# The scan stage's weights: high halves made on ScalarE at each move of a projection, low halves alone on GpSimd

## The chip, the cores and the metric

The kernel runs on one core of one Trainium2 chip. The metric is the device time of one execution in microseconds (us), from the first to the last instruction with what lies around them. Each execution is timed alone; the time of the kernel before is the median of three runs.

A core has a matrix engine (TensorE, in the profile PE for its matmuls and PEld for its weight loads), VectorE (DVE), ScalarE (ACT), GpSimd (POOL) and SyncE (SP), which only issues DMAs here. Each engine runs its own list of instructions in order and waits on semaphores, which are counters that other instructions raise when they end. A wait holds up everything behind it on its engine.

## The reference, cut to what matters

The program is one inference step of a two-layer decoder, for a prompt of 1024 tokens and 8 single-token samples that share the weights: 1032 token columns in all. The second layer holds the stage that the change touches, a Mamba-2 block:

```
proj = h @ w_in                       # 1024 -> 2048 (z) + 3072 (x, B, C) + 32 (dt)
xbc  = silu(causal_dwconv(xbc, w) + conv_b)
# per group of 8 heads, chunks of 128 tokens, state S (64 x 128 per head):
y_diag = (C B^T * decay) @ (x * dt)
y_off  = C @ S_in * exp(a_cs)
S      = exp(a_end) * S + B^T @ (x * dt * to_end)
y  = (y_diag + y_off + d_skip * x) * silu(z)
y  = y * rsqrt(mean(y*y over the group's 512 channels) + eps) * norm_w
out = y @ w_out
```

There are 4 groups and 8 chunks in each. The samples have one step of the same recurrence, each with a state of its own.

## The kernel before, in words

Everything is fp32, but a product is made of three matmuls on split operands: an operand is written as a high half (`fp32r`) and a low half (what the rounding left), and `three` multiplies high by high, high by low and low by high. So each block of weights has to be split before TensorE can use it. A block, here called a unit, is 128 x 1024 weights (512 KB). SP loads it into one of two slots of `w_raw`; its high half goes to `w_hi`, its low half to `w_lo` in the same slot.

Four kinds of semaphore pass a slot round. `w_loaded[s]` says that the raw weights have landed. `w_used[s]` says that TensorE is done with the slot's previous unit: `take` waits for the new unit's `w_split` and hands back a mark that the first matmul of the new unit raises for the other slot (`mark`, `project_part`, L762). `w_split[s]` says that both halves are there, and lets SP load again.

In the kernel before, GpSimd makes both halves of every unit from the first mixer on: `split` (L641) waits for `w_loaded` and `w_used` and calls `split_to`, whose L627 adds zero to the raw weights (the high half) and whose L630 subtracts the high half from the raw weights (the low half). In the opening stage, which makes keys and values of the memory, ScalarE makes the high halves by a plain copy (`w_hi_half`) and VectorE the low ones.

The scan stage lies between about 1205 and 2135 us. Its units are, in order: dt, B and C of group 0, then for each group four units of x, four of z, B and C of the next group (not in the last group), and four of the output projection. A unit's eight k steps of nine matmuls take TensorE about 11.4 us. The x units and the first z unit run one after another; ScalarE moves each result out of PSUM and starts its convolution (`conv_in`), VectorE adds three taps (L2150), ScalarE applies SiLU (`conv_finish`).

The other three z units are cut up and used as filling between the pieces of the chunk loop (`fills`, `fill`): TensorE takes the second z unit in chunk 0, the third in chunk 3, the fourth in chunk 6. In each chunk ScalarE prepares the decay matrix of the next chunk (`decays`: eight Relu of 128 columns, L1657, then one Exp, L1660) and copies B (`b_natural`), VectorE multiplies the two (`decay_cb`, L2217 and L2218) and then adds up `y_nat` (L2265), which TensorE turns in `chunk_out` (L1221). GpSimd updates the samples' states (`sample`, L695 to L703) between its splits. When a z unit is finished, ScalarE moves its result (`z_in`, L1705): after chunk 2 and after chunk 5. After chunk 5 it also applies SiLU to two z tiles (L1732).

At a group's end VectorE multiplies by silu(z) (L2286) and sums the squares (L2310, L2313), TensorE sums them over channels (`token_sums`, L802), ScalarE takes the root, TensorE spreads the scale (L811), and VectorE and ScalarE make `o_hi` and `o_lo` (L2317) for the output projection (L787).

Nothing is planned by a cost model: each engine's order is the order in which its block of the source is written, and the semaphores alone set the times. The SiLU, Exp and Sqrt tables of ScalarE are loaded by an instruction that the compiler puts right ahead of the activation that needs them.

## Time and profile before

| | us |
|---|---|
| median of 3 runs | 2497.88 (2495.99 to 2498.31) |
| the profiled execution | 2494.27 |
| its span, first to last instruction | 2492.5 |

| engine | busy us | share of the span | instructions |
|---|---|---|---|
| PE | 2302.7 | 92% | 14815 |
| PEld | 2215.2 | 89% | 14815 |
| DVE | 1251.9 | 50% | 1925 |
| POOL | 864.6 | 35% | 448 |
| ACT | 659.3 | 26% | 1155 |

The chain of work that ended last is 77% PE, 11% DVE, 5% ACT, 3% DMA, 2% POOL. A share of busy time is a mean over all stages; what an engine's work is worth has to be read at the places where TensorE waits.

### The profile page before, as it was taken

How to read it: one execution, taken by the hardware profiler on the slowest of the kernel's cores; microseconds unless marked ns; L12 is line 12 of the kernel's file. 1: busy time of each engine (PE TensorE's matmuls, PEld its weight loads, DVE VectorE, ACT ScalarE, POOL GpSimd, SP SyncE). 2: the span in 40 equal slices, each digit the busy share in tenths (PEclk: the TensorE clock that was granted, in tenths of full speed). 3: DMA queues.
4: the chain of work that ended last, by engine and by line, in shares of the span. 5: the costliest groups of instructions: out<-in, count | busy, mean ns of one | idle time of the engine just before them, and what ended most of it. 6: DMA issues, size and time to landing. Idle time of an engine off the chain costs nothing.

```text
span 2492.5 us, 35310 instructions
## 1 busy us (share of the span) xinstructions
PE 2302.7 (92%) x14815; PEld 2215.2 (89%) x14815; DVE 1251.9 (50%) x1925; ACT 659.3 (26%) x1155; POOL 864.6 (35%) x448
## 2 busy tenths in 40 slices
PE   8989999999999979998779999999999996899986
PEld 8989999999999978997779899889989985889976
DVE  5644543322333254445626753863675485454454
ACT  5511100000000033222342442342244233232223
POOL 0044443343434323332124524433453442333320
PEclk9999999999999989999889999999999997899998
DMA  8621111111111114333012322421331231143321
GB/s 248 210 85 43 45 46 42 51 42 50 42 50 42 51 28 160 113 112 104 26 54 78 108 72 56 126 63 57 81 111 61 59 105 53 34 150 112 123 94 68
DMA packets 256633, 202.99 MB, mean 81 GB/s; under 512 B 7453, under 2 KB 239597, under 8 KB 255439
## 3 DMA queue, kind: packets, MB, share of 16 engines
q1 hardware_dynamic: 206296, 128.81, 17.9%
q10 hardware_dynamic: 50207, 72.35, 8.9%
q8 instruction: 93, 1.52, 0.3%
q14 instruction: 37, 0.30, 0.0%
HBM read 180.68 MB, written 21.14 MB: 81 GB/s over the span
## 4 chain that ended last, share of the span: by engine, by line
PE 77%; DVE 11%; ACT 5%; DMA 3%; issue 2%; POOL 2%; ACTq 0%; DVEq 0%; SPq 0%; POOLq 0%
PE acc L762 43%; PE acc L787 13%; PE acc L981 5%; PE acc L1063 2%; PE acc L879 1%; PE M L1044 1%; PE acc L1206 1%; PE acc L811 1%; PE M L802 1%; PE acc L1030 1%; DVE o_lo L2317 1%; DMA w_raw<-in_w_xa_k 1%; DVE sq_sum L1908 1%; POOL w_hi L627 1%; PE acc L932 1%
## 5 line engine op out<-in xcount | busy, mean ns | idle before, releaser
L627 POOL TENSOR_TENSOR w_hi<-w_raw,zero 128x1024 fp32r<-128x1024 f32 x153 | 298.0, 1948 | 1378.3 <-PE acc L762 851.8
L762 PE MATMUL acc<-h_hi,w_hi 128*128 128x344 f32 x2520 | 568.8, 334 | 30.9 <-POOL w_lo L630 20.4
L762 PE MATMUL acc<-h_lo,w_hi 128*128 128x344 f32 x2520 | 541.3, 324 | 0.0
L762 PE MATMUL acc<-h_hi,w_lo 128*128 128x344 f32 x2520 | 539.0, 323 | 0.0
L762 PEld LDWEIGHTS acc<-h_hi,w_hi 128*128 128x128 f32 x2520 | 425.5, 191 | 55.3 <-issue 31.6
L762 PEld LDWEIGHTS acc<-h_lo,w_hi 128*128 128x128 f32 x2520 | 431.6, 191 | 0.0
L762 PEld LDWEIGHTS acc<-h_hi,w_lo 128*128 128x128 f32 x2520 | 427.1, 191 | 0.0
L630 POOL TENSOR_TENSOR w_lo<-w_raw,w_hi 128x1024 fp32r<-128x1024 f32 x153 | 405.5, 2651 | 12.0
L1898 DVE TENSOR_TENSOR x<-acc,x 128x1032 f32<-128x1032 f32 x160 | 196.8, 1232 | 327.5 <-PE acc L787 254.7
L2150 DVE SCALAR_TENSOR_TENSOR xb<-raw,prm,xb 128x1024 f32<-128x1024 f32 x48 | 99.2, 2067 | 104.0 <-ACT xb L1630 102.8
L1657 ACT ACTIVATE dec<-dec,acs_p 128x128 f32<-128x128 f32 x256 | 78.1, 388 | 55.5 <-DMA dec<-acs_rows 55.5
L787 PE MATMUL acc<-o_hi,w_hi 128*128 128x344 f32 x384 | 82.2, 322 | 10.1 <-DVE o_lo L2317 8.7
L787 PE MATMUL acc<-y_hi,w_hi 128*128 128x344 f32 x384 | 82.3, 323 | 5.0 <-DVE y_lo L2032 5.0
L879 PE MATMUL acc<-m_hi,w_hi 128*128 128x256 f32 x256 | 75.4, 295 | 10.4 <-DVE w_lo L1841 9.2
L787 PE MATMUL acc<-y_hi,w_lo 128*128 128x344 f32 x384 | 82.6, 324 | 0.0
L787 PE MATMUL acc<-y_lo,w_hi 128*128 128x344 f32 x384 | 82.3, 323 | 0.0
L787 PE MATMUL acc<-o_lo,w_hi 128*128 128x344 f32 x384 | 82.0, 322 | 0.0
L787 PE MATMUL acc<-o_hi,w_lo 128*128 128x344 f32 x384 | 81.9, 322 | 0.0
L1533 ACT ACTIVATE prob<-M,mx 128x256 f32<-128x256 f32 x64 | 30.4, 475 | 185.6 <-DVE mx L2073 148.8
L2008 DVE TENSOR_TENSOR cv<-acc,c_sb 128x1032 f32<-128x1032 f32 x8 | 9.9, 1233 | 129.8 <-PE acc L762 129.8
L787 PEld LDWEIGHTS acc<-o_hi,w_hi 128*128 128x128 f32 x384 | 64.5, 189 | 11.7 <-issue 7.2
L879 PE MATMUL acc<-m_hi,w_lo 128*128 128x256 f32 x256 | 72.4, 283 | 0.0
(307 smaller groups left out, 3752.9 us busy)
## 6 DMA issues: line engine op xcount, KB each, us to landing
w_raw<-in_w_in_even SPq DMA_DIRECT2D x48, 512.0 KB, 3.8
w_raw<-in_w_in_odd SPq DMA_DIRECT2D x41, 512.0 KB, 4.0
cache<-in_cache_mem_k ACTq DMA_DIRECT2D x16, 1024.0 KB, 6.7
cache<-in_cache_mem_v ACTq DMA_DIRECT2D x16, 1024.0 KB, 5.1
dec<-acs_rows ACTq DMA_DIRECT2D x32, 512.0 KB, 4.8
w_raw<-in_w_xa_k SPq DMA_DIRECT2D x16, 512.0 KB, 5.3
w_raw<-in_w_xa_v SPq DMA_DIRECT2D x16, 512.0 KB, 4.3
w_raw<-in_w_out_even SPq DMA_DIRECT2D x16, 512.0 KB, 3.6
```

What stands on the lines that cost most here:

```text
L627: pool.tensor_tensor(hi, raw_ap, zcol.to_broadcast([P, width]), ALU.add).then_inc(w_hi_done, 1)
L630: pool.tensor_tensor(lo, raw_ap, hi.bitcast(F32), ALU.subtract).then_inc(done, 1)
L762: ins = pe.matmul(acc[a][:, n * 512:n * 512 + CH], wt[:, s, w], mv[:, k, n * CH:(n + 1) * CH], start=(k == 0 and j == 0), stop=(k == KT - ...
L787: ins = pe.matmul(acc[a][:, n * 512:n * 512 + CH], wt[:, s, at:at + P], mv[:, k, n * CH:(n + 1) * CH], start=(k == 0 and q == 0), stop=(k ...
L802: ins = pe.matmul(into[0:rows, i:i + 1], src[:, i * P:i * P + rows], one, start=True, stop=True)
L879: ins = pe.matmul(acc[s][:, 1024:1024 + NM], wt[:, s, w], mv[:, k, :], start=(k == 0 and j == 0), stop=(k == KT - 1 and j == 2))
L981: ins = pe.matmul(acc[a][:, n * 512:n * 512 + CH], wt[:, s, w:w + P], mv[:, k, n * CH:(n + 1) * CH], start=(k == 0 and q == 0), stop=(k == ...
L1063: ins = pe.matmul(mixed, a[:, 1, at:at + P], b[:, m, :], start=(m == 0 and j == 0), stop=(m == 1 and j == 2))
L1533: act.activation(prob[:, i % 2, :], MS[i % 2][:, 0:NM], ACT.Exp, bias=mx[:, i:i + 1], scale=-1.0, accum_out=rsum[:, i:i + 1]).then_inc(exp ...
L1657: ins = act.activation(dec[m % 3][:, e, :], dec[m % 3][:, e, :], ACT.Relu, scale=-1.0, bias=acs_p[:, c, h:h + 1])
L1898: dve.tensor_tensor(t3(x[:, m, :]), a3(a), t3(x[:, m, :]), ALU.add).then_inc(moved[a], 1)
L2150: ins = dve.scalar_tensor_tensor(out=dst[:, 0:TP], in0=raw[:, k:k + TP], scalar=sw[:, k, src:src + 1], in1=dst[:, 0:TP], op0=ALU.mult, op1 ...
```

## The change

From the third unit of the scan stage on, ScalarE makes the high half of each unit (`w_hi_scan`) and GpSimd only the low half (`scan_low`). ScalarE's copy has the same two waits that GpSimd's first instruction had, `w_loaded` and `w_used`, and stands at fixed places in ScalarE's list: behind the first half of each convolution, behind each move of a z unit, and, between two groups, behind each of the three decay matrices. These are 55 units. The first two units of the stage and all other stages stay as they are. Some semaphores are merged besides (`table_r` and `m_hi_ready` into `set_up`, `a_ready` into `dt_step`), with the counts waited for raised to match.

```diff
+            scan_units = [0]
+
+            def scan_low(count=1):
+
+                for _ in range(count):
+                    s, _ = t.unit()
+                    scan_units[0] += 1
+                    pool.wait_ge(scan_hi_done, scan_units[0])
+                    pool.tensor_tensor(w_lo[:, s, :], w_raw[:, s, :], w_hi[:, s, :].bitcast(F32), ALU.subtract).then_inc(w_split[s], 1)
...
-            split(3)
+            split(2)
+            scan_low()
...
-                split(6)
+                scan_low(6)
                 sample(0)
-                split()
+                scan_low()
...
-                split(4 if last else 5)
+                scan_low(4 if last else 5)
...
+            unit_at = [32 + 22 + 42 + 16 + 2]
+
+            def w_hi_scan():
+
+                s, n = unit_at[0] % 2, unit_at[0] // 2 + 1
+                unit_at[0] += 1
+                act.wait_ge(w_loaded[s], 16 * n)
+                act.wait_ge(w_used[s], n)
+                copy(w_hi[:, s, :], w_raw[:, s, :], scan_hi_done)
+
+            w_hi_scan()
...
             conv_tile(0, bc[:, 1, :], 20, 2)
+            w_hi_scan()
             sample_finish(bc, 1)
...
-                conv_tile(1, xb[:, 0, :], XT * g, 6 * g + 3)
+                conv_in(1, 6 * g + 3, xb[:, 0, :], XT * g)
+                w_hi_scan()
+                conv_finish(xb[:, 0, :], XT * g, 6 * g + 3)
...
                 z_in(0, 1, ACT.Silu)
+                w_hi_scan()
...
                     if c == 2:
                         z_in(1, 0, ACT.Copy)
+                        w_hi_scan()
                     if c == 5:
                         z_in(2, 0, ACT.Copy)
+                        w_hi_scan()
                         for i in (1, 2):
...
                 z_in(3, 0, ACT.Silu)
+                if not last:
+                    w_hi_scan()
...
                     conv_in(1, 6 * g + 7, bc[:, 0, :], 17 + g)
+                    w_hi_scan()
                 root(M1, g + 4, XT * P)
...
-                    for c in range(3):
-                        decays(g + 1, c)
+                    w_hi_scan()
+                    decays(g + 1, 0)
+                    w_hi_scan()
+                    decays(g + 1, 1)
+                    w_hi_scan()
+                    decays(g + 1, 2)
+                    w_hi_scan()
+                else:
+                    for _ in range(3):
+                        w_hi_scan()
```

How the lists of instructions move at three places. Line numbers of the changed kernel are higher by 10 to 32 for the same statement.

ScalarE, between chunk 5 and chunk 6 of group 1, before. `zb<-acc` is the move of the third z unit, `zb<-zb` the two SiLU, `dec` the decay matrix of chunk 7, `b_nat` the copy of B.

```order
L1705 ACTIVATE zb<-acc 128x1032 [waits result]
L1732 ACT_TABLE_LOAD
L1732 ACTIVATE zb<-zb 128x1032
L1732 ACTIVATE zb<-zb 128x1032 [waits moved0]
L1657 ACTIVATE dec_123<-dec_123,acs_p 128x128 [waits d_loaded0]
L1657 ACTIVATE dec_123<-dec_123,acs_p 128x128 x7
L1660 ACT_TABLE_LOAD
L1660 ACTIVATE dec_123<-dec_123 128x1024 [waits clamped]
L1300 ACTIVATE b_nat<-M 128x128 [waits s_done,cb_done]
```

And in the changed kernel:

```order
L1728 ACTIVATE zb<-acc 128x1032 [waits result]
L1310 ACTIVATE w_hi<-w_raw 128x1024 [waits w_used1,w_loaded1]
L1762 ACT_TABLE_LOAD
L1762 ACTIVATE zb<-zb 128x1032
L1762 ACTIVATE zb<-zb 128x1032 [waits moved0]
L1678 ACTIVATE dec_123<-dec_123,acs_p 128x128 [waits d_loaded0]
L1678 ACTIVATE dec_123<-dec_123,acs_p 128x128 x7
L1681 ACT_TABLE_LOAD
L1681 ACTIVATE dec_123<-dec_123 128x1024 [waits clamped]
L1310 ACTIVATE b_nat<-M 128x128 [waits s_done,cb_done]
```

One instruction has come in, and with it a wait on `w_used1`; the table load, both SiLU, the decay matrix of chunk 7 and the copy of B stand behind it. Between chunk 2 and chunk 3 the same instruction comes in between the move of the second z unit and the decay matrix of chunk 4.

ScalarE, at the end of group 1, before: the squares, the first half of B's convolution for the next group, the root.

```order
L1745 ACTIVATE t_sq<-xb 128x1032 [waits t_added,yz_ready] x3
L1300 ACTIVATE raw<-acc 128x1032 [waits kept,tapped,result]
L1630 ACTIVATE bc<-raw,prm 128x1024 [waits moved1]
L1300 ACTIVATE s_keep<-raw 128x11
L1305 ACT_TABLE_LOAD
L1305 ACTIVATE sd<-M,cst 128x8 [waits summed]
L1306 ACTIVATE sd<-M,cst 8x1
```

And in the changed kernel:

```order
L1777 ACTIVATE t_sq<-xb 128x1032 [waits t_added,yz_ready] x3
L1310 ACTIVATE raw<-acc 128x1032 [waits kept,tapped,result]
L1651 ACTIVATE bc<-raw,prm 128x1024 [waits moved1]
L1310 ACTIVATE s_keep<-raw 128x11
L1310 ACTIVATE w_hi<-w_raw 128x1024 [waits w_used1,w_loaded1]
L1315 ACT_TABLE_LOAD
L1315 ACTIVATE sd<-M,cst 128x8 [waits summed]
L1316 ACTIVATE sd<-M,cst 8x1
```

The root and its table load now stand behind a wait for `w_used1`, which TensorE raises only after its `token_sums`.

GpSimd, around the sample 0 of group 0, before:

```order
L627 TENSOR_TENSOR w_hi<-w_raw,zero 128x1024 [waits w_used0,w_loaded0]
L630 TENSOR_TENSOR w_lo<-w_raw,w_hi 128x1024 [waits w_hi_done]
L695 TENSOR_TENSOR st<-st,dab 128x512 [waits dab_ready,st_loaded0]
L700 TENSOR_TENSOR bx<-bcs,xd 128x512 [waits xd_ready,st_read,bc_loaded0]
L703 TENSOR_TENSOR st<-st,bx 128x512 [waits st_part]
L627 TENSOR_TENSOR w_hi<-w_raw,zero 128x1024 [waits w_used1,w_loaded1]
L630 TENSOR_TENSOR w_lo<-w_raw,w_hi 128x1024 [waits w_hi_done]
```

And in the changed kernel:

```order
L656 TENSOR_TENSOR w_lo<-w_raw,w_hi 128x1024 [waits scan_hi_done] x7
L705 TENSOR_TENSOR st<-st,dab 128x512 [waits dab_ready,st_loaded0]
L710 TENSOR_TENSOR bx<-bcs,xd 128x512 [waits xd_ready,st_read,bc_loaded0]
L713 TENSOR_TENSOR st<-st,bx 128x512 [waits st_part]
L656 TENSOR_TENSOR w_lo<-w_raw,w_hi 128x1024 [waits scan_hi_done]
```

GpSimd has one instruction for a unit where it had two, in the same places among the samples, and waits for ScalarE's copy instead of for the slot.

## Rows read from the trace of the kernel before

**Rows 1.** Windows: length; busy PE, PEld, DVE, ACT, POOL; clock; DMA. Scan stage, chunks 6.

```profile
1205.00:2135.00 930.00, 851.77 (x5367) 805.31 (x5367) 552.26 (x898) 330.47 (x561) 368.69 (x208) 0.95 0.26 74
1414.00:1420.00 6.00, 5.61 (x38) 5.13 (x38) 4.29 (x16) 0.00 (x0) 3.51 (x3) 1.00 0.15 44
1631.00:1637.00 6.00, 6.00 (x27) 4.96 (x27) 3.82 (x15) 0.00 (x0) 2.73 (x3) 0.72 0.17 46
```

**Rows 2.** Waits of PE in 1205 to 2135: total us, times, longest.

```profile
PE M L802 <- DVE t_sum L2313: 21.3, 4, 10.9
PE M L1221 <- DVE y_nat L2265: 11.7, 8, 2.0
...
PE acc L787 <- DVE o_lo L2317: 8.7, 3, 4.9
```

**Rows 3.** GpSimd's instructions on `w_raw`: ns min/median/max.

```profile
L627 POOL TENSOR_TENSOR w_hi<-w_raw,zero x153: 1892/1895/2695, 131.1 to 2429.2; 128x1024 fp32r<-128x1024 f32 x153
L630 POOL TENSOR_TENSOR w_lo<-w_raw,w_hi x153: 2339/2415/3502, 133.5 to 2431.2; 128x1024 fp32r<-128x1024 f32 x153
```

**Rows 4.** ScalarE's high halves in the opening stage, by line and form: busy, mean ns.

```profile
L1300 ACT ACTIVATE w_hi<-w_raw 128x1024 fp32r<-128x1024 f32 x32 | 33.9, 1061 | 32.0 <-DMA w_raw<-in_w_xa_k 13.1 <-PE acc L879 12.1 <-DMA w_raw<-in_w_xa_v 6.2
```

**Rows 5.** Timeline, chunks 5 and 6 of group 1: start us, us, instruction [idle before].

```profile
1621.80 2.02 ACT L1732 ACTIVATE zb<-zb 128x1032 f32<-128x1032 f32 x2
1622.36 1.90 POOL L627 TENSOR_TENSOR w_hi<-w_raw,zero 128x1024 fp32r<-128x1024 f32 x1 [6.91 <-PE acc L762]
...
1628.78 0.30 DVE L2217 TENSOR_TENSOR M<-M,table 128x128 f32<-128x128 f32 x1 [3.97 <-ACT b_nat L1300]
...
1630.99 0.44 PE L1221 MATMUL M<-table,y_nat 128*128 128x128 f32 x2 [2.04 <-DVE y_nat L2265]
```

**Rows 6.** Timeline, chunks 2 to 4 of group 1.

```profile
1592.29 1.03 ACT L1705 ACTIVATE zb<-acc 128x1032 f32<-128x1032 f32 x1 [2.71 <-PE acc L762]
...
1595.19 1.89 POOL L627 TENSOR_TENSOR w_hi<-w_raw,zero 128x1024 fp32r<-128x1024 f32 x1 [6.89 <-PE acc L762]
1596.65 0.26 ACT L1300 ACTIVATE b_nat<-M 128x128 f32<-128x128 f32 x1
1597.56 0.28 DVE L2217 TENSOR_TENSOR M<-M,table 128x128 f32<-128x128 f32 x1
...
1600.21 0.49 PE L1221 MATMUL M<-table,y_nat 128*128 128x128 f32 x3
...
1610.23 0.66 PE L1221 MATMUL M<-table,y_nat 128*128 128x128 f32 x4 [0.91 <-DVE y_nat L2265]
```

**Rows 7.** Timeline, chunk 0 of group 1.

```profile
1569.16 1.89 POOL L627 TENSOR_TENSOR w_hi<-w_raw,zero 128x1024 fp32r<-128x1024 f32 x1 [2.34 <-PE acc L762]
1570.48 1.12 DVE L2261 TENSOR_TENSOR S<-S,cdec 128x512 f32<-128x512 f32 x1
...
1574.18 0.60 PE L1221 MATMUL M<-table,y_nat 128*128 128x128 f32 x4
```

**Rows 8.** Timeline, end of group 1, from the last chunk to the spread of the scale.

```profile
1644.91 0.19 DVE L2277 TENSOR_TENSOR xb<-xb,dsk 128x32 f32<-128x32 f32 x1
1645.11 1.89 POOL L627 TENSOR_TENSOR w_hi<-w_raw,zero 128x1024 fp32r<-128x1024 f32 x1 [8.92 <-PE acc L762]
1645.14 1.91 DVE L2278 TENSOR_TENSOR xb<-xb,yss 128x32 f32<-128x32 f32 x1
...
1659.61 3.70 PE L802 MATMUL M<-cst,t_sum 128*128 128x1 f32 x18 [3.46 <-DVE t_sum L2313]
1660.51 1.28 ACT L1305 ACT_TABLE_LOAD   x1
...
1667.46 0.72 PE L811 MATMUL acc<-table,rstd 128*128 128x128 f32 x5
```

**Rows 9.** Timeline, output projection of group 3.

```profile
2103.89 2.92 DVE L2317 TENSOR_TENSOR o_lo<-xb,o_hi 128x1032 fp32r<-128x1032 f32 x1
```

**Rows 10.** Timeline, start of group 0.

```profile
1300.93 0.59 PE L1227 MATMUL M<-table,bc 128*8 128x128 f32 x2 [11.60 <-ACT bc L1641]
```

More of the change, by code:

```diff
@@ L311, in build @@
         w_hi_done = sem("w_hi_done")
+        scan_hi_done = sem("scan_hi_done")
         w_split = [sem("w_split0"), sem("w_split1")]
@@ L413, in build @@
         t_sq_ready = sem("t_sq_ready")
-        table_r = sem("table_r")
+        set_up = sem("set_up")
         tables = sem("tables")
@@ L1315, in _ @@
             act.wait_ge(tables, 16)
-            copy(table[:, :], table_in[:, 0:C_INV], table_r)
-            copy(cst[:, :], table_in[:, C_INV:C_N], table_r)
+            copy(table[:, :], table_in[:, 0:C_INV], set_up)
+            copy(cst[:, :], table_in[:, C_INV:C_N], set_up)
             for i in range(MT):
                 act.wait_ge(mem_turned, i + 1)
-                copy(m_hi[:, :, i * P:(i + 1) * P], acc[i][:, 0:1024].rearrange("p (k m) -> p k m", k=KT), m_hi_ready)
+                copy(m_hi[:, :, i * P:(i + 1) * P], acc[i][:, 0:1024].rearrange("p (k m) -> p k m", k=KT), set_up)
             def w_hi_half(u):
@@ L1712, in ssm_group @@
                 for i, a in ((1, 0), (2, 1), (3, 0)):
-                    conv_tile(a, xb[:, i, :], XT * g + i, 6 * g + 3 + i)
+                    conv_in(a, 6 * g + 3 + i, xb[:, i, :], XT * g + i)
+                    w_hi_scan()
+                    conv_finish(xb[:, i, :], XT * g + i, 6 * g + 3 + i)
                 sample_finish(xb, 2 * g + 2)
@@ L1757, in ssm_group @@
                         decay_load(g + 1, c)
-                    conv_tile(0, bc[:, 1, :], 21 + g, 6 * g + 8)
+                    conv_in(0, 6 * g + 8, bc[:, 1, :], 21 + g)
+                    w_hi_scan()
+                    conv_finish(bc[:, 1, :], 21 + g, 6 * g + 8)
                     sample_finish(bc, 2 * g + 3)
-                    for c in range(3):
-                        decays(g + 1, c)
+                    w_hi_scan()
+                    decays(g + 1, 0)
+                    w_hi_scan()
+                    decays(g + 1, 1)
+                    w_hi_scan()
+                    decays(g + 1, 2)
+                    w_hi_scan()
+                else:
+                    for _ in range(3):
+                        w_hi_scan()
                 for m in range(KT):
@@ L1815, in _ @@
             for i in range(MT):
-                dve.wait_ge(m_hi_ready, i + 1)
+                dve.wait_ge(set_up, 2 + i + 1)
                 at = slice(i * P, (i + 1) * P)
```

18 lines of the change are left out of this document (8 added, 10 removed).

## The prediction

> **What bounds the kernel now.** I read the busy shares by stretch first. In the scan stage, 930 us long, TensorE is busy for 851.8 us, 92%, while ScalarE has 330.5 and GpSimd 368.7 us of work [rows 1]. Neither helper is short of time over the stage. What GpSimd's work can cost has to be read where TensorE waits, so the waits of TensorE come second: the largest are the sums of squares at the groups' ends (21.3 us in four) and the turning of `y_nat` in the chunk loop (11.7 us in eight) [rows 2]. The reader is to see that neither is a wait for weights. Third, the timelines around one wait of each kind, in group 1, whose pattern the other groups repeat.
>
> A GpSimd high half takes 1.90 us, a low half 2.42, each at the median [rows 3]; ScalarE's copy of the same size takes 1.06 us [rows 4]. A unit is needed some 11.4 us after its slot is freed, so 4.3 us of splitting is hidden already, and 3.5 us would be hidden as well. The 55 units take 55 x 1.9 = 104 us from GpSimd and put 55 x 1.06 = 58 us on ScalarE; in the sum neither counts. What counts is where ScalarE now has to wait, and which waits of VectorE on GpSimd go.
>
> **Where GpSimd's high half is in the way now.** At the end of group 1 a VectorE instruction on 32 columns takes 1.91 us, its neighbour of the same size 0.19; it starts 0.03 us after GpSimd's high half and ends with it [rows 8]. So the two engines shut each other out there. The Trainium skill, page "SBUF — State Buffer", section "SBUF: two separate sides", calls this an exclusive lock, taken by a VectorE instruction with two SBUF inputs or by a GpSimd one, and says that the loser "fully blocks"; by that rule, the trace agrees, ScalarE's copy blocks nobody.
>
> Group ends, groups 0 to 2. Without the high half the 32-column instruction takes 0.19 instead of 1.91 us: 1.7 us earlier. ScalarE makes its copy behind the move of the fourth z unit, from about 1645.3 to 1646.4, so the low half comes at 1646.5 in place of 1647.1 and gives back some 0.2 us. I take 1.5 us off each of three waits of 3.46 us [rows 8]: 4.5 us gained. Bounds: 0 if the low half now meets more VectorE work, and 3.46 x 3 = 10.4 us if the whole waits go. The cover: ScalarE's root now stands behind a copy that waits for TensorE's first matmul after the sums. By these rows (1.5 us earlier) that is at 1662.2, the copy ends at 1663.3, the Sqrt table (1.28 us [rows 8]) at 1664.5, the scale at about 1665.2. TensorE wants it when it has done two k steps, before at 1667.46 [rows 8], now 1666.0. It fits by 0.8 us; if that cover is gone, every microsecond counts three times.
>
> Last output projection. In group 3 an `o_lo` takes 2.92 us [rows 9], as it starts while GpSimd's high half runs. TensorE waits for `o_lo` three times, 8.7 us, of which the first wait, 4.9 us, is VectorE's own chain; the other two, 3.8 us [rows 2], stand behind the two collisions, with the high and then the low half. ScalarE now makes that copy only behind all four `o_hi`, so both are moved behind the chain. I take 3.6 us gained, the bounds 0 and 3.8. Behind it ScalarE's copies for the last two units wait for TensorE to begin the two units before them, up to 17 us later, and the squares of the next norm are queued behind. They catch up before the last tile; one `x` tile comes about 0.4 us late. Net 3.2 us gained.
>
> **Where ScalarE's copy waits.** The copy waits for `w_used`, which TensorE raises with the first matmul of the next unit. In the chunk loop this is not at once after the move.
>
> Chunk 6 (four times). The third z unit is moved, then the copy waits until TensorE takes the fourth. GpSimd's high half started there at 1622.36 [rows 5], so ScalarE's starts at about 1622.2 and ends at 1623.2. Now the SiLU table is loaded, 1.28 us, so that the first SiLU starts at 1624.5, where it started at 1621.80 [rows 5]: 2.7 us later. Behind it on ScalarE stand the second SiLU, the decay matrix of chunk 7 and the copy of B, and for these VectorE already waits 3.97 us, and TensorE, for VectorE, 2.04 us [rows 5]. Nothing is left to hide it: 4 x 2.7 = 10.8 us lost. Bounds: 0 (if something other than ScalarE ended the wait) and 4 x 3.0.
>
> Chunk 3 (four times). Move until 1593.32, copy from about 1595.0 to 1596.1, then the decay matrix of chunk 4 and B: 2.8 us later. B ended at 1596.91 and VectorE took it up at 1597.56 [rows 6]: 0.65 us of cover. So VectorE is 2.2 us late, and TensorE some 1.7 us: where it does wait for VectorE, in chunk 6, its turning of `y_nat` follows L2217 by 1630.99 - 1628.78 = 2.2 us [rows 5], so here `y_nat` was there at 1599.8 and TensorE came at 1600.21 [rows 6] with 0.45 us in hand. A chunk later TensorE waited 0.91 us for VectorE [rows 6]; VectorE's own wait for a sample's state falls away there, since GpSimd is a microsecond ahead, so that about 1 us is won back. I take 0.7 us each, 2.9 in all; bounds 0 and 4 x 1.75 = 7.
>
> Chunk 0 (four times). Before, GpSimd's high half ran from 1569.16 to 1571.05, VectorE's scaling of `S` (two SBUF inputs) began at 1570.48 and ended at 1571.60 [rows 7], 0.55 us after the high half: it got in between the two halves. Now ScalarE's copy ends at about 1570.1 and GpSimd's low half starts at 1570.2, ahead of VectorE by some 0.3 us, and keeps it out to 1572.6. `S` is then done at 1573.15, 1.55 us late, and L2217 behind it too. By the same 2.2 us `y_nat` is there at 1575.3 in place of 1573.7; TensorE came at 1574.18 [rows 7], so it loses 1.1 us: 4.3 us in all. If VectorE comes first, it is 0. I take 4.3, since the order of the two starts is that of the rows. The rule of the Trainium skill named above gives the same 4.3 us, as whoever starts first keeps the port for its whole instruction; if the two shared it, nearly nothing would be lost.
>
> Start of the stage (once). TensorE waits 11.60 us for the samples' part of B and C [rows 10]. ScalarE's copy for the second x unit now stands right ahead of it, +1.06 us, and the low half, which GpSimd made long before, follows it: 1.06 + 2.42 less about 0.4 between the two rows of TensorE. I take 3.1 us lost; bounds 1.1 and 3.5.
>
> The granted clock. After the 2.04 us wait in group 1 the six us around chunk 6 run at a mean clock of 0.72, in group 0 at 1.00 [rows 1]. Of the two levels, 2.4 and 1.2 GHz, the lower one is granted for about 3.4 of these us; it costs half of that, 1.7 us. Waits of 4.7 us should bring it in all four groups, two more than before: 3.4 us lost. Bounds 0 and, if it comes twice as long and after chunk 3 too, 10 us.
>
> The other copies (x, B, C, and between the groups) stand before waits of several us that ScalarE has anyway, so they cost nothing; the merged semaphores change no wait.
>
> **Sum.** 10.8 + 2.9 + 4.3 + 3.1 + 3.4 - 4.5 - 3.2 = 16.8 us lost. Against the profiled execution: 2494.27 + 16.8 = 2511.1 us. That execution lies 3.6 us under the median of the runs, 2497.88; against the median it is 2514.7 us, 0.7% slower. A measurement of this kernel can tell about 0.2%, 5 us, from no change.
>
> **Rivals.**
> - *The relief decides* (faster). The mechanism is the lock: the gains at the group ends and in the last projection (4.5 + 3.2 us) stand, the groups' ends gain up to another 3 us, and two such waits as the 0.91 us one go as well, while the copy's wait in chunks 3 and 6 would have to be covered. Place: VectorE's chain behind each chunk. It decides if chunk 6 costs under 1 us instead of 2.7. For it: VectorE's stretched instructions. Against it: the 3.97 us that VectorE waits for ScalarE. It gives 3.1 - 4.5 - 3.2 - 3 - 1.8 = -9.4 us, 2488.5 us. Chance 0.06.
> - *Half absorbed.* The chunk 6 cost stands, chunks 0 and 3 and the clock cost nothing: 10.8 + 3.1 - 4.5 - 3.2 = 6 us, 2504 us. For it: slack of 0.5 us here and there; against it, that TensorE is 92% busy and has little to absorb with. Chance 0.16, a third of it within 0.2%.
> - *The clock and chunk 3 in full*: 10.8 + 7 + 4.3 + 3.1 + 10 - 4.5 - 3.2 = 27.5 us, 2525 us. For it: the lower clock came after a wait of only 2.04 us. Chance 0.17.
> - *The change doesn't do what it says*: the low half comes so late that TensorE waits for weights at many takes. Against it: 11.4 us for 3.5 us of work. Where it does happen, it is in the start term. Chance 0.02, over 2530 us.
> - *Root late*: the 0.8 us of cover at the groups' ends is gone, and the gain there turns into a loss of 1 to 2 us each. It would add about 6 us to the forecast. With the forecast, in its range.
>
> **How the numbers follow.** Forecast 0.55 (2507 to 2521), absorbed 0.16, full 0.17, late weights 0.02, relief 0.06, and 0.04 for no change left over by terms that cancel. Range 2501 to 2526 us: it takes in most of the absorbed and the full case. Faster by over 0.2%: 0.06; within 0.2%: a third of the absorbed case and the 0.04, 0.10; slower 0.84.
>
> **What would show it.** In the changed profile: between chunk 5 and 6 the copy `w_hi` starts within 0.3 us of TensorE's first matmul of the fourth z unit, the first SiLU comes 2.7 us later than before relative to the move, TensorE's wait before L1221 in chunk 6 is 4 to 5 us in place of 2.04. In chunk 3 a new wait of 1 to 2 us appears, in chunk 0 one of about 1 us with `S<-S,cdec` stretched to over 2 us. The wait for `t_sum` in groups 0 to 2 is about 2 us, and VectorE's L2278 takes 0.2. In the first group TensorE waits for `w_lo` behind L1227. I am wrong if chunk 6's wait stays near 2 us, if `S` gets in ahead of the low half, or if the scale at the groups' ends comes late.

## The result, and the profile after

The changed kernel takes 2517.13 us, the median of four runs (2514.92 to 2522.31), against 2498.1 us (2495.99 to 2502.57) for the kernel before in the same comparison. The ratio is 1.0077, with a 95% interval of 1.0055 to 1.0098: slower by 0.8%, where 2514.7 us had been forecast. A second comparison of the same two kernels gave 1.0095 (1.008 to 1.0111).

The profiled execution took 2514.92 us, with a span of 2513.1 us, 20.6 us more than before. First, the instruction groups that the change touches, from the page of the profile after: count, busy time and mean of one, then the engine's idle time ahead of them and what ended it.

```profile
L626 POOL TENSOR_TENSOR w_hi<-w_raw,zero 128x1024 fp32r<-128x1024 f32 x98 | 191.8, 1957 | 933.9 <-PE acc L772 547.0
...
L656 POOL TENSOR_TENSOR w_lo<-w_raw,w_hi 128x1024 fp32r<-128x1024 f32 x55 | 134.0, 2437 | 552.0 <-ACT w_hi L1310 552.0
L629 POOL TENSOR_TENSOR w_lo<-w_raw,w_hi 128x1024 fp32r<-128x1024 f32 x98 | 257.6, 2629 | 7.7
...
L1310 ACT ACTIVATE w_hi<-w_raw 128x1024 fp32r<-128x1024 f32 x87 | 92.0, 1057 | 152.3 <-PE acc L797 61.1
```

The change does what it says: 55 of GpSimd's 153 high halves [rows 3] are gone, and ScalarE has 87 copies in place of 32 [rows 4], at 1057 ns each. The lines of TensorE, ScalarE and VectorE have moved on: L1221 is now L1231, L1227 is L1237, L762 is L772, L802 is L812, L2217 is L2260, L2261 is L2304.

Second, TensorE's waits in the scan, 1205 to 2160 us.

```profile
PE M L1231 <- DVE y_nat L2308: 36.4, 12, 11.1
PE M L812 <- DVE t_sum L2356: 16.2, 4, 10.9
PE M L1237 <- ACT bc L1662: 12.6, 1, 12.6
...
PE acc L797 <- DVE o_lo L2360: 4.9, 1, 4.9
...
PE acc L772 <- POOL w_lo L656: 3.5, 2, 1.8
```

Against [rows 2], the wait for `y_nat` in the chunk loop has grown from 11.7 to 36.4 us (+24.7), the wait for `t_sum` has shrunk from 21.3 to 16.2 (-5.1), and the wait for `o_lo` from 8.7 to 4.9 (-3.8). Of the two waits for GpSimd's `w_lo` at L656 one, at the start of the stage, is new.

Third, chunk 6 of group 1, which answers to [rows 5]: start, length, instruction, idle time before it.

```profile
1631.46 1.06 ACT L1310 ACTIVATE w_hi<-w_raw 128x1024 fp32r<-128x1024 f32 x1 [1.83 <-PE acc L772]
1632.54 1.28 ACT L1762 ACT_TABLE_LOAD   x1
...
1633.84 2.02 ACT L1762 ACTIVATE zb<-zb 128x1032 f32<-128x1032 f32 x2
...
1640.47 0.26 ACT L1310 ACTIVATE b_nat<-M 128x128 f32<-128x128 f32 x1
...
1640.82 0.30 DVE L2260 TENSOR_TENSOR M<-M,table 128x128 f32<-128x128 f32 x1 [5.32 <-ACT b_nat L1310]
...
1643.03 0.69 PE L1231 MATMUL M<-table,y_nat 128*128 128x128 f32 x2 [4.92 <-DVE y_nat L2308]
```

The copy waits 1.83 us for TensorE to take up the next unit; only then come the table load, two SiLU, the decay matrix and `b_nat`, and VectorE and TensorE one behind the other. TensorE waits 4.92 us in place of 2.04. Groups 0 to 2 all show this. The last group doesn't:

```profile
2068.64 0.37 SPq L571 DMA_DIRECT2D st<-in_state_ssm  x1
2069.06 0.51 SPq L572 DMA_DIRECT2D bcs<-bc_rows  x1
2069.61 0.47 SPq L473 DMA_DIRECT2D w_raw<-in_w_out_odd  x1
...
2075.22 1.06 ACT L1310 ACTIVATE w_hi<-w_raw 128x1024 fp32r<-128x1024 f32 x1 [8.03 <-DMA w_raw<-in_w_out_odd]
...
2086.77 1.11 PE L1231 MATMUL M<-table,y_nat 128*128 128x128 f32 x4 [11.11 <-DVE y_nat L2308]
```

Here the copy waits 8.03 us, not for TensorE but for its unit's data: SyncE issues that load at 2069.61, behind the load of the last sample's state, and it lands 5.6 us later, at 2075.20, when the copy starts. TensorE waits 11.11 us.

Fourth, chunk 0 of group 1, answering to [rows 7], with TensorE's new wait behind it:

```profile
1576.27 1.06 ACT L1310 ACTIVATE w_hi<-w_raw 128x1024 fp32r<-128x1024 f32 x1 [2.20 <-PE acc L772]
...
1577.40 2.35 POOL L656 TENSOR_TENSOR w_lo<-w_raw,w_hi 128x1024 fp32r<-128x1024 f32 x1 [3.63 <-ACT w_hi L1310]
1577.64 2.66 DVE L2304 TENSOR_TENSOR S<-S,cdec 128x512 f32<-128x512 f32 x1
...
1582.42 0.66 PE L1231 MATMUL M<-table,y_nat 128*128 128x128 f32 x4 [0.93 <-DVE y_nat L2308]
```

GpSimd's low half starts 0.24 us ahead of VectorE's scaling of `S`, which then lasts 2.66 us and ends 0.55 us after it. Chunk 3 shows a new wait of 1.71 us, in return for chunk 4's 0.91 us [rows 6]:

```profile
1610.42 0.66 PE L1231 MATMUL M<-table,y_nat 128*128 128x128 f32 x4 [1.71 <-DVE y_nat L2308]
```

Fifth, the end of group 1 [rows 8] and the start of the stage [rows 10]. The first row is the new wait for the sums, then ScalarE's copy ahead of the root, and the matrix operation that takes the scale, which doesn't wait:

```profile
1669.61 2.07 PE L812 MATMUL M<-cst,t_sum 128*128 128x1 f32 x18 [1.76 <-DVE t_sum L2356]
1672.13 1.06 ACT L1310 ACTIVATE w_hi<-w_raw 128x1024 fp32r<-128x1024 f32 x1 [1.64 <-PE acc L772]
1673.21 1.28 ACT L1315 ACT_TABLE_LOAD   x1
...
1675.69 2.57 PE L821 MATMUL acc<-table,rstd 128*128 128x128 f32 x17
```

```profile
1302.20 2.34 POOL L656 TENSOR_TENSOR w_lo<-w_raw,w_hi 128x1024 fp32r<-128x1024 f32 x1 [43.69 <-ACT w_hi L1310]
...
1302.28 0.59 PE L1237 MATMUL M<-table,bc 128*8 128x128 f32 x2 [12.59 <-ACT bc L1662]
...
1304.60 0.66 PE L772 MATMUL acc<-h_hi,w_hi 128*128 128x344 f32 x1 [1.73 <-POOL w_lo L656]
```

Where the time went, from one chunk 0 to the next by the rows of L1199 and L1209: groups 0 to 2 took 216.63, 216.77 and 216.65 us and now take 220.27, 217.92 and 219.63; the last, to the sums of squares of the next norm, took 158.78 and now takes 167.05. With 3.2 us at the start that is 19.2 of the 20.6 us; the rest lies outside the scan.

### The profile page after: what moved, and what is told of

Read it like the earlier page. It is cut to its first block, busy times and chain, and to the rows that moved or that the text cites. A ratio compares the mean times of both kernels' runs of the same rounds, so it can differ in the third digit from the quotient of the medians.

```text
span 2513.1 us, 35310 instructions
## 1 busy us (share of the span) xinstructions
PE 2305.7 (92%) x14815; PEld 2217.0 (88%) x14815; DVE 1247.7 (50%) x1925; ACT 713.3 (28%) x1210; POOL 750.4 (30%) x393
## 4 chain that ended last, share of the span: by engine, by line
PE 77%; DVE 10%; ACT 6%; DMA 3%; issue 3%; POOL 1%; ACTq 0%; SPq 0%; DVEq 0%; POOLq 0%
PE acc L772 43%; PE acc L797 13%; PE acc L991 5%; PE acc L1073 2%; PE M L1054 1%; PE acc L889 1%; PE acc L1216 1%; PE acc L821 1%; PE M L812 1%; PE acc L1040 1%; ACT dec L1678 1%; DMA w_raw<-in_w_xa_k 1%; DVE sq_sum L1951 1%; PE acc L942 1%; PE acc L1209 1%
## 5 line engine op out<-in xcount | busy, mean ns | idle before, releaser
L772 PE MATMUL acc<-h_hi,w_hi 128*128 128x344 f32 x2520 | 570.0, 335 | 31.9 <-POOL w_lo L629 18.4
L772 PE MATMUL acc<-h_lo,w_hi 128*128 128x344 f32 x2520 | 542.6, 324 | 0.0
L772 PE MATMUL acc<-h_hi,w_lo 128*128 128x344 f32 x2520 | 539.6, 323 | 0.0
L772 PEld LDWEIGHTS acc<-h_hi,w_hi 128*128 128x128 f32 x2520 | 426.0, 192 | 56.3 <-issue 30.3
L626 POOL TENSOR_TENSOR w_hi<-w_raw,zero 128x1024 fp32r<-128x1024 f32 x98 | 191.8, 1957 | 933.9 <-PE acc L772 547.0
L772 PEld LDWEIGHTS acc<-h_lo,w_hi 128*128 128x128 f32 x2520 | 433.0, 192 | 0.0
L772 PEld LDWEIGHTS acc<-h_hi,w_lo 128*128 128x128 f32 x2520 | 427.8, 191 | 0.0
L656 POOL TENSOR_TENSOR w_lo<-w_raw,w_hi 128x1024 fp32r<-128x1024 f32 x55 | 134.0, 2437 | 552.0 <-ACT w_hi L1310 552.0
L629 POOL TENSOR_TENSOR w_lo<-w_raw,w_hi 128x1024 fp32r<-128x1024 f32 x98 | 257.6, 2629 | 7.7
L1310 ACT ACTIVATE w_hi<-w_raw 128x1024 fp32r<-128x1024 f32 x87 | 92.0, 1057 | 152.3 <-PE acc L797 61.1
```

The costliest lines, as they stand in the source:

```text
L626: pool.tensor_tensor(hi, raw_ap, zcol.to_broadcast([P, width]), ALU.add).then_inc(w_hi_done, 1)
L629: pool.tensor_tensor(lo, raw_ap, hi.bitcast(F32), ALU.subtract).then_inc(done, 1)
L656: pool.tensor_tensor(w_lo[:, s, :], w_raw[:, s, :], w_hi[:, s, :].bitcast(F32), ALU.subtract).then_inc(w_split[s], 1)
L772: ins = pe.matmul(acc[a][:, n * 512:n * 512 + CH], wt[:, s, w], mv[:, k, n * CH:(n + 1) * CH], start=(k == 0 and j == 0), stop=(k == KT - ...
L1310: return act.activation(out, in_, ACT.Copy).then_inc(done, 1)
```

## The experiments

Each kernel's time stands beside that of the kernel before, taken with it on the same chip: 2498.83 us for the first four kernels here, 2498.80 for the last two and 2497.53 for the four in between. Three of the kernels have a single time, and for them the trace is what counts. For the scan alone I give the time from the samples' first matrix operation (L1227, L1237) to the sums of squares of the next norm: 858.2 us before, 876.4 after, and 879.9 in the second profile of the changed kernel. That number leaves out the stages ahead of the scan, where nothing is changed and profiles still differ by up to 5 us; TensorE's lower clock is granted for 58 to 82 us there.

**The changed kernel once more.** No edit.

> The changed kernel once more, as the measure for the runs beside it on the same chip. It should stand 17 to 21 us above the kernel before, as the first comparison had it (a ratio of 1.0055 to 1.0098), with a wait of 4.9 us for the copy at line 1231 in chunk 6 of groups 0 to 2 and of 11.1 us in the last group.

2522.23 us (2517.75 to 2523.8) against 2498.83: 23.4 us slower, more than the 17 to 21 expected. The waits are those of the first profile: 4.9 us in chunk 6 of groups 0 to 2, 11.1 us in the last.

**One copy moved back.**

```diff
                     if c < TT - 1:
                         b_natural(c + 1)
+                    if c == 6:
+                        w_hi_scan()
...
                     if c == 5:
                         z_in(2, 0, ACT.Copy)
-                        w_hi_scan()
```

> One of the four copies of a group is moved back: ScalarE makes the high half behind chunk 6 only after chunk 7's natural B, not between the copy and the SiLU of the z tiles. Theory (ScalarE's program order sets the loss: the copy waits for TensorE to leave its unit, and chunk 7's natural B stands behind it): the wait at line 1231 in chunk 6 falls from 4.9 to about 2.0 us in groups 0 to 2 and from 11.1 to about 2.0 us in the last, 4 x 2.9 + 6.2 = some 18 us in all, less what the sample behind chunk 6 may lose because its low half comes later (some 2 us a group at the outside). The time comes to 2500 to 2505 us. Rival A (the loss is ScalarE's 1.06 us of added work a copy and the clock, wherever the copy stands): the wait stays near 4 us, and the time within 4 us of the changed kernel's. Rival B (TensorE would have lost the time to the clock in any case): the wait goes, the time stays, and the low-clock stretches grow by as much.

2497.14 us, ratio to before 0.9996 (0.9987 to 1.0005): 25.1 us under the changed kernel's 2522.23, and so one of the three copies in each group's chunk loop accounts for the whole loss in net terms. The same number of copies runs on ScalarE. In chunk 6 of group 1:

```profile
1634.45 0.26 ACT L1310 ACTIVATE b_nat<-M 128x128 f32<-128x128 f32 x1
1634.60 1.05 ACT L1310 ACTIVATE w_hi<-w_raw 128x1024 fp32r<-128x1024 f32 x1
1634.80 0.30 DVE L2261 TENSOR_TENSOR M<-M,table 128x128 f32<-128x128 f32 x1 [4.39 <-ACT b_nat L1310]
...
1637.01 0.66 PE L1231 MATMUL M<-table,y_nat 128*128 128x128 f32 x4 [2.02 <-DVE y_nat L2309]
```

`b_nat` comes first, the copy behind it, and the wait is 2.02 us again in all four groups, the last among them. The total of the waits for `y_nat` falls from 36.4 to 18.6 us, by 17.8 where some 18 was expected. No sample is late enough for TensorE to wait for it. Rivals A and B both fall: the cost hung on the copy's place, and the time came back with the wait. The gain of 25.1 us is larger than the expected 18, and the time lies below the expected 2500 to 2505; the scan's segment shortened by 20.7 us against the first profile and 24.1 against the second, which had 7 us more of the lower clock.

**All four copies moved back** (the first stands ahead of `decays(0, c)` for the first three chunks, the others behind `b_natural`).

```diff
+            w_hi_scan()
             for c in range(3):
                 decays(0, c)
...
-            w_hi_scan()
...
                 z_in(0, 1, ACT.Silu)
-                w_hi_scan()
...
                     if c < TT - 1:
                         b_natural(c + 1)
+                    if c in (0, 3, 6):
+                        w_hi_scan()
...
                         z_in(1, 0, ACT.Copy)
-                        w_hi_scan()
...
                         z_in(2, 0, ACT.Copy)
-                        w_hi_scan()
...
```

> The copies behind chunks 0, 3 and 6 stand behind the natural B of the next chunk, and the copy at a group's start ahead of the first decays. The copies on ScalarE are as many as in the changed kernel. Theory: the waits that the change added (0.9, 0.8 net and 2.9 us a group, 6.2 in the last, 1.7 at the first group's start) go, and what it gave (1.7 us at each of three group ends, 3.8 less 0.4 at the last projection) stays: 3 x 1.7 + 3.4 = 8.5 us below the kernel before, 2489 to 2495 us, if the samples are not late. Rival (the work moved to ScalarE and the copies' waits cost wherever they stand): no better than the kernel before, 2500 us or more, with new waits of TensorE for ScalarE behind the moved copies.

2488.65 us, ratio 0.996 (0.9946 to 0.9973): faster than the kernel before by 10.2 us, of which the scan shows 7.5 (858.2 to 850.7). The gains of the change are kept and most of its losses are gone. The start's wait for `w_lo` is gone. But chunk 0's 0.93 us is not:

```profile
1569.44 2.35 POOL L656 TENSOR_TENSOR w_lo<-w_raw,w_hi 128x1024 fp32r<-128x1024 f32 x1 [3.63 <-ACT w_hi L1310]
1569.67 2.67 DVE L2303 TENSOR_TENSOR S<-S,cdec 128x512 f32<-128x512 f32 x1
1574.46 0.66 PE L1231 MATMUL M<-table,y_nat 128*128 128x128 f32 x4 [0.93 <-DVE y_nat L2307]
```

Behind `b_natural` the low half still starts 0.23 us ahead of VectorE. In this the expectation was wrong: that wait doesn't hang on the copy's place behind `b_natural`. The wait of 1.71 us in chunk 3 is gone, and chunk 4 has one of 1.34. So the time came out just under the expected 2489 to 2495 us although these two waits cost 5.4 us more in the four groups than the 0.9 us waits of the kernel before; TensorE had the lower clock for 48.5 us of the scan, against 62.9 in the kernel before.

**The group end's copy alone** (the kernel before, with one high half a group made by ScalarE in groups 0 to 2; the changed kernel's `scan_low` and its merging of `a_ready` into `dt_step` come with it).

```diff
...
-                split(4 if last else 5)
+                if not last:
+                    scan_low()
+                split(4)
...
                 z_in(3, 0, ACT.Silu)
+                if not last:
+                    u = 124 + 14 * g
+                    act.wait_ge(w_loaded[u % 2], 16 * (u // 2 + 1))
+                    act.wait_ge(w_used[u % 2], u // 2 + 1)
+                    copy(w_hi[:, u % 2, :], w_raw[:, u % 2, :], scan_hi_done)
...
```

> The kernel before, and of the change only one copy a group: the high half of the unit that is split behind chunk 7 is made by ScalarE behind the last z tile, its low half by GpSimd; all other high halves stay on GpSimd. Theory (this is the place that the change's gain comes from, since two adds of VectorE wait there behind GpSimd's high and low half): the wait for the t sums falls from 3.46 to about 1.8 us at three group ends, 5 us in all, 2491 to 2495 us, and the chunks' waits stay as they were (2.04 us in chunk 6). Rival (VectorE's adds wait for GpSimd's low half whoever makes the high half, or ScalarE's root is late behind the copy): within 2 us of the kernel before.

2494.29 us, ratio 0.9983 (0.9973 to 0.9994), 4.5 us faster. The wait for `t_sum` is 1.74 us at each of the three group ends, and the waits for `y_nat` and `o_lo` are as before (11.7 and 8.7 us). At the end of group 1 nothing of GpSimd's stands beside VectorE's short instructions:

```profile
1641.59 0.19 DVE L2292 TENSOR_TENSOR xb<-xb,dsk 128x32 f32<-128x32 f32 x1
1641.81 0.19 DVE L2293 TENSOR_TENSOR xb<-xb,yss 128x32 f32<-128x32 f32 x1
1641.93 1.05 ACT L1310 ACTIVATE w_hi<-w_raw 128x1024 fp32r<-128x1024 f32 x1
```

**The same, and GpSimd kept busy at the old place** (edit against the kernel just described).

```diff
             def scan_low():
-                s, _ = t.unit()
+                s, n = t.unit()
                 scan_units[0] += 1
+                pool.wait_ge(w_loaded[s], 16 * n)
+                pool.wait_ge(w_used[s], n)
+                pool.tensor_tensor(w_lo[:, s, :], w_raw[:, s, :], zcol.to_broadcast([P, 1024]), ALU.add).then_inc(w_hi_done, 1)
+                halves[0] += 1
+                pool.wait_ge(w_hi_done, halves[0])
                 pool.wait_ge(scan_hi_done, scan_units[0])
```

> The kernel with the group-end copy alone on ScalarE, and GpSimd does an addition of the same shape and operands as the high half that it was relieved of (its output is overwritten by the low half) at the place where that stood. ScalarE still makes the copy. Theory (the gain at a group's end is that VectorE is no longer shut out by GpSimd's high half): VectorE's 32-column instruction (line 2293) takes 1.9 us again in place of 0.2, and TensorE's wait for the t sums is back at about 3.4 us from 1.74, three times. Rival (the gain comes from the earlier low half or from ScalarE's order): it stays between 1.7 and 2.5 us.

The theory held. The scan takes 858.0 us, as in the kernel before, against 853.4 without the addition; the single time, 2494.13 us, can't show a difference of this size.

```profile
1645.03 1.89 POOL L656 TENSOR_TENSOR w_lo<-w_raw,zero 128x1024 fp32r<-128x1024 f32 x1 [8.92 <-PE acc L777]
1645.06 1.92 DVE L2298 TENSOR_TENSOR xb<-xb,yss 128x32 f32<-128x32 f32 x1
1645.18 1.05 ACT L1315 ACTIVATE w_hi<-w_raw 128x1024 fp32r<-128x1024 f32 x1
```

The 32-column instruction takes 1.92 us again and the wait for the sums is 3.46 us three times. ScalarE's copy beside it takes 1.05 us: it is in nobody's way. So the gain at the group ends is the absence of GpSimd's instruction, not the earlier high half. (The `xb<-xb,zb` pair right behind takes 4.59 us beside GpSimd's low half with the addition and without it, and in the changed kernel too: that part of the collision the change does not remove, and the low half's own start, which the addition shifts as well, is not what brings the wait back.)

**The last group's load issued earlier.**

```diff
+                    if b == 0 and last:
+                        load(wo.rearrange("(k p) n -> p k n", p=P)[:, XT * g:XT * g + XT, 0:D // 4], 4)
...
                 for i in range(4):
-                    load(wo.rearrange("(k p) n -> p k n", p=P)[:, XT * g:XT * g + XT, i * wide:(i + 1) * wide], 4)
+                    if i or not last:
+                        load(wo.rearrange("(k p) n -> p k n", p=P)[:, XT * g:XT * g + XT, i * wide:(i + 1) * wide], 4)
```

> The changed kernel, and only the load of the last group's first output unit is moved: SyncE issues it ahead of that group's samples, where the other groups load the next B, and not behind them. Question: why the copy behind chunk 6 costs TensorE 11.1 us in the last group and 4.9 us in the three before it. Theory (ScalarE's copy waits there for its unit's load, which stands in SyncE's list behind the samples' stores): the wait at line 1231 in chunk 6 of the last group falls from 11.1 to about 4.9 us, and the end of the scan comes some 6 us earlier relative to the group's start; groups 0 to 2 stay at 4.9. Rival (something of the last group's own, such as VectorE's or GpSimd's samples, is late): it stays near 11 us.

```profile
2075.49 1.06 ACT L1313 ACTIVATE w_hi<-w_raw 128x1024 fp32r<-128x1024 f32 x1 [1.83 <-PE acc L775]
...
2087.06 1.12 PE L1234 MATMUL M<-table,y_nat 128*128 128x128 f32 x4 [4.92 <-DVE y_nat L2311]
```

The copy waits 1.83 us for TensorE as in the other groups, TensorE 4.92 in place of 11.11, and the last group takes 161.1 us in place of 167.1. The 6.2 us were the load's place in SyncE's list. The single time, 2515.5 us, doesn't show it: this execution came to the samples' first matrix operation 3.8 us later than the first profile of the changed kernel.

**Chunk 0's low half half a microsecond later.**

```diff
+                s, n = unit_at[0] % 2, unit_at[0] // 2 + 1
+                act.wait_ge(w_loaded[s], 16 * n)
+                act.wait_ge(w_used[s], n)
+                act.activation(w_hi[:, s, 0:384], w_raw[:, s, 0:384], ACT.Copy).then_inc(pre, 1)
+                act.wait_ge(pre, g + 1)
                 w_hi_scan()
```

> The changed kernel, and in chunk 0 ScalarE first copies 384 of the unit's 1024 columns and then the whole unit, so that the high half, and with it GpSimd's low half, comes some 0.5 us later. Nothing else changes. Theory (a lock, and whoever starts first keeps it: GpSimd's low half starts 0.25 us ahead of VectorE's scaling of S and keeps it out): with the later low half VectorE gets in first, the scaling takes 1.1 us in place of 2.7, the wait of 0.92 us at line 1231 in chunk 0 is gone in all four groups, and the low half is the one that is stretched. The later start makes the wait shorter. Rival (the copy or the low half delays chunk 0 by being late or by sharing bandwidth): the wait grows to about 1.4 us, or stays at 0.9.

```profile
1578.08 1.06 ACT L1311 ACTIVATE w_hi<-w_raw 128x1024 fp32r<-128x1024 f32 x1
1578.89 0.69 DVE L2310 TENSOR_TENSOR S<-S,cdec 128x512 f32<-128x512 f32 x1
1579.22 2.60 POOL L657 TENSOR_TENSOR w_lo<-w_raw,w_hi 128x1024 fp32r<-128x1024 f32 x1 [4.17 <-ACT w_hi L1311]
...
1582.60 0.60 PE L1232 MATMUL M<-table,y_nat 128*128 128x128 f32 x4
```

More work on ScalarE, a later low half, and the wait is gone in all four groups, which with the clock takes the scan from 876.4 to 871.5 us; the single time was 2514.95. `S` takes 0.69 us where 1.1 was expected; the low half is stretched instead, from 2.35 to 2.60 us. The rival had the sign of the effect wrong. The Trainium skill's rule, "SBUF — State Buffer", section "SBUF: two separate sides", is that whoever starts first keeps the shared port; the trace agrees, with the stretch on VectorE (2.66 us) in one order and on GpSimd (2.60 us) in the other.

**The SiLU of z tiles 1 and 2 moved as well.** On top of the four moved copies, the loop over `(1, 2)` with its two SiLU leaves `decays` of chunk 7 and stands behind the chunk loop, ahead of `z_in(3, 0, ACT.Silu)`.

> The kernel with all four copies moved back, and the SiLU of the second and third z tiles moved from before chunk 6's decay matrix to behind chunk 7, ahead of the fourth tile's: one SiLU table load a group instead of the one in the chunk loop and the one behind it (the loads in between change with the order of the functions). Theory (what TensorE still waits for in chunk 6, 2.0 us, is VectorE waiting for natural B behind two SiLU and two table loads on ScalarE): that wait and its low-clock stretches go, 4 x 2.0 us and up to 1.7 us of clock, if the two SiLU, 2.1 us, fit behind chunk 7: 2479 to 2484 us. Rival (the two SiLU move into ScalarE's path at the group's end, where the sums of squares wait for the fourth z tile): the wait for the t sums grows by 1 to 2 us in all four groups and eats half or more of it, 2484 to 2490 us.

2478.29 us, ratio 0.992 (0.9907 to 0.9934), just under the expected 2479 to 2484 and 10.4 us under the kernel with the copies moved alone. The two were taken beside different runs of the kernel before: they lie 19.2 and 10.2 us under those, so that 9.1 us is the fairer number. The wait in chunk 6 is gone and the wait for the sums stays at 1.74 us; the rival falls.

**Only the SiLU moved**, in the kernel before:

```diff
                         z_in(2, 0, ACT.Copy)
-                        for i in (1, 2):
-                            if i == 2:
-                                act.wait_ge(moved[0], t.taken[0] + 1)
-                            act.activation(zb[:, i, :], zb[:, i, :], ACT.Silu).then_inc(z_ready, 1)
+                for i in (1, 2):
+                    if i == 2:
+                        act.wait_ge(moved[0], t.taken[0] + 1)
+                    act.activation(zb[:, i, :], zb[:, i, :], ACT.Silu).then_inc(z_ready, 1)
                 z_in(3, 0, ACT.Silu)
```

> The kernel before, and only the SiLU of the second and third z tiles is moved from the chunk loop to behind chunk 7; all high halves stay on GpSimd. Theory (the SiLU and their table loads stand in ScalarE's path in chunk 6 and cost 2.0 us of wait a group besides half a microsecond at chunk 5's and 6's turns and the clock; they are independent of where the copies are made): the wait at line 1221 in chunk 6 goes in all four groups, the time falls by as much as all_late_silu lies below all_late, 10.4 us, to 2486 to 2490 us. Rival (the SiLU are only free to move because the copies' low halves come at the right time, or the group's end gets longer while GpSimd still makes both halves there): the wait for the t sums grows from 3.46 us, and the gain is under 6 us.

2483.28 us, ratio 0.9944 (0.993 to 0.9958): 15.5 us faster, below the expected 2486 to 2490, and faster than the kernel before and the changed kernel without any change to the weights. The wait for the sums stays at 3.46 us at each group end, so the rival falls here too. The mismatch with 10.4 lies mostly outside the scan: there the two steps are equal, 858.2 to 843.9 (-14.3) and 850.7 to 836.6 (-14.1), while the profile with the copies and the SiLU moved came to it 2.9 us later than the one with the copies alone. A group shows more than its wait. Group 0 of the kernel before, then of this one: the stretch, its length, the busy times of PE, PEld, DVE, ACT and POOL, the mean clock, the DMA share and GB/s.

```profile
1350.33:1566.96 216.63, 207.77 (x1299) 197.27 (x1299) 131.54 (x218) 77.17 (x133) 92.48 (x52) 0.98 0.28 80
```

```profile
1351.11:1562.76 211.65, 204.84 (x1299) 194.38 (x1299) 134.17 (x218) 74.61 (x131) 93.41 (x52) 0.99 0.29 81
```

It is 5.0 us shorter, of which 2.0 is the wait; TensorE's same 1299 matrix operations take 2.9 us less, as the lower clock, 1.2 GHz, is granted for 3.4 us of that group and not 10.2.

**A version that beats both.** The copies and SiLU moved, and in chunks 0 and 3 GpSimd makes both halves again.

```diff
-                scan_low()
+                split()
                 sample(1)
                 sample(2)
-                scan_low()
+                split()
...
-                    if c in (0, 3, 6):
+                    if c == 6:
                         w_hi_scan()
```

> The kernel with all copies and the SiLU moved back, and GpSimd makes both halves again of the units behind chunks 0 and 3; ScalarE makes the other high halves. Theory (the 0.92 us in chunk 0 is VectorE shut out by a low half that starts just ahead of its scaling of S, and between GpSimd's two halves VectorE gets in; in chunk 3's stretch the wait was 0.91 us with GpSimd's two halves and is 1.33 us now): 4 x 0.92 + 4 x 0.4 = 5.3 us less than all_late_silu, 2471 to 2475 us. Rival (with the SiLU gone from its place the two engines meet elsewhere, and GpSimd's longer split makes samples late): within 2 us of all_late_silu.

2473.76 us (2472.31 to 2475.53), ratio 0.9905 (0.9891 to 0.9919): 25 us faster than the kernel before, and in the expected range. Chunk 0 has no wait, chunk 4 one of 0.9 us, and the scan takes 831.3 us, 5.3 less than with ScalarE's copies in those chunks. VectorE's `S` gets in between the two halves:

```profile
1563.98 1.89 POOL L626 TENSOR_TENSOR w_hi<-w_raw,zero 128x1024 fp32r<-128x1024 f32 x1 [2.53 <-PE acc L772]
1565.30 1.12 DVE L2305 TENSOR_TENSOR S<-S,cdec 128x512 f32<-128x512 f32 x1
1565.95 2.71 POOL L629 TENSOR_TENSOR w_lo<-w_raw,w_hi 128x1024 fp32r<-128x1024 f32 x1
```

## Why the prediction was right, and where it wasn't

The sign, the mechanism and the range held. That the time came within 2.4 us of the forecast, 2517.13 against 2514.7, is in part luck: the loss against the kernel before was 19.0 us in one comparison and 23.4 in the other, where 16.8 had been forecast, and 6.2 us of it come from a wait that the prediction did not see, while the steps that it did name came out some 3 us too dear. By the prediction's own steps, with what the trace after measured:

| step | forecast | measured |
|---|---|---|
| chunk 6, four times | +10.8 (2.7 each) | +11.5 (2.88 each) |
| chunk 6 of the last group, its load | not seen | +6.2 |
| chunk 3 | +2.9 | +3.2 (1.71 less 0.91) |
| chunk 0 | +4.3 | +3.7 (0.93 each) |
| start | +3.1 | +2.7 (0.99 and 1.73) |
| clock | +3.4 | +1.1 (what is left of the scan's growth without the waits), and +4.6 in the second profile |
| group ends | -4.5 | -5.1 (3.46 to 1.75) |
| last projection | -3.2 | -3.4 (3.8 less 0.39) |
| `x` in the projections of groups 0 to 2 | - | -0.9 (0.48 to 0.17 each) |
| sum | +16.8 | +19.0 |

*Chunk 6.* Right, and shown three ways: the rows of after, the kernel with that copy alone moved (2.02 us again), and the kernel with all moved. The copy began 0.49 us behind TensorE's first matrix operation of the next unit (1630.97), where under 0.3 had been named as the sign, and the table load and the SiLU came behind it. From the start of the move to the first SiLU it is 5.23 us (1628.61 to 1633.84) where it was 2.35 (1619.45 to 1621.80): 2.88 us more, as the wait.

*The last group.* This is the step that failed. The prediction said "Chunk 6 (four times)" and that the copy waits for `w_used`; the copy also waits for `w_loaded`, and in the last group that came last. The prediction read group 1 and let it stand for four, though the last group's next unit isn't B's but an output unit. GpSimd's list has an `if not last` there: in the kernel before it made that high half only behind the last two samples, at 2069.61, 13.2 us after SyncE had issued the load at 2056.37. ScalarE's list has no such exception: it puts the copy into chunk 6 in every group, and in the last the load, which SyncE issues only behind the last sample's state, is not there yet. So the change also moved the operation, not only to another engine but ahead in time, and comparing the two lists would have shown it. The kernel with that load issued earlier has the 6.2 us back. The range absorbed them.

*Chunk 0.* Right, down to the order of the two starts, 0.24 us apart where 0.3 was forecast. The kernel with the delayed low half shows that this order decides.

*Chunk 3.* The size came out, by the two waits (four times 0.7 is 2.8, not 2.9, which changes nothing). That the 1.71 us is ScalarE's lateness and not a collision was not separated by a run of its own: VectorE waits 0.70 us for `b_nat` there, but its `S` is also stretched to 2.66 us just before, and with the copy moved 1.34 us stay in chunk 4.

*Start.* A lock and two waits as forecast. Moving the copy took the 1.73 us and most of the 0.99 away (11.74 us).

*Group ends.* Right in place, size and cause; GpSimd's substitute addition brought the whole wait back. The root, whose cover of 0.8 us was in doubt, is not late: ScalarE's table load for it starts at 1673.21, and TensorE's L821 follows without a wait. The prediction put the copy 4.1 us behind the first sum, and it starts 2.5 us behind it (1669.61 to 1672.13), so there was more cover than reckoned.

*Last projection.* Both waits behind the collisions went, and one `x` is 0.39 us late, as forecast. No run takes this place by itself; that the group-end kernel, which leaves the last group as it was, keeps the full 8.7 us of waits for `o_lo` fits.

*The clock.* A term by its size uncertain, and it stayed so: with the waits taken off, the scan grew by 1.1 us in one profile of the changed kernel and 4.6 us in the other. The lower clock was granted in it for 62.9 us before, 74.3 in the first profile after and 81.2 in the second. Group 1's wait of 4.92 us is followed by 6 us at a mean of 0.72, as before, so the longer wait added nothing there. In group 0, where none had come at this place before, it came now, but over a stretch in which TensorE was busy for only 3.74 of 6.50 us (group 0, then group 1):

```profile
1420.00:1426.50 6.50, 3.74 (x14) 3.74 (x15) 4.69 (x16) 1.75 (x3) 0.48 (x1) 0.54 0.06 17
1642.40:1648.40 6.00, 5.37 (x24) 4.89 (x25) 4.17 (x16) 0.00 (x0) 2.03 (x2) 0.72 0.01 3
```

Of the rivals, "half absorbed" and "the clock and chunk 3 in full" lie on either side of the result; "the relief decides" would have needed chunk 6 to cost under 1 us. With the copies moved back the gains are what is left, and that kernel's 2488.65 us lies by chance beside this rival's 2488.5: the extra gains that the rival counts on did not come.

## What to carry to other kernels

Work given to an engine with time to spare costs by where it stands in that engine's order: in chunk 6 a copy of 1.06 us, put ahead of what a chain needs, cost TensorE 2.9 us where it had to wait for a buffer and 9.1 where it had to wait for a load, and nothing behind the next chunk's natural B. So list every wait of a moved instruction, for every pass of the loop, the last above all, and place it behind the last thing that somebody is waiting for. When the gain of moving work is that two engines stop shutting each other out, look first at the instructions that collide: here one copy a group kept the gain at the group ends, and in chunks 0 and 3 GpSimd's two halves were better left where they were.

## What the runs showed of the hardware that was not expected

- A later start can shorten a wait. With GpSimd's low half 0.24 us ahead of VectorE's `S`, `S` takes 2.66 us; with it 0.33 us behind, `S` takes 0.69 and the low half 2.60.
- A VectorE instruction on 32 columns that starts 0.03 us after a GpSimd one of 1.89 us takes 1.92 us, alone 0.19.
- Moving the two SiLU took a wait of 2.0 us of TensorE out of each group and made group 0 shorter by 5.0 us, the next two by 3.8 and 3.6. Beyond the wait itself the same 1299 matrix operations took 2.9 us less in group 0, as 6.8 us fewer were granted 1.2 GHz; the prediction had 1.7 us for this.
- Between profiles of kernels that are alike up to the scan, the time to its start differed by up to 5 us, with 58 to 82 us at the lower clock in the first 1290 us. For effects of a few microseconds the length of a stage, and the waits within it, tell more than one kernel's total.
